# Decode attention scores as sixteen 128-key products in place of eight 256-key products

## The diff under test

A half's 512 keys in each of four row groups are multiplied as four products of 128 keys, one to each column group, so that a step has 16 products on all sixteen 32x32 tiles; before, it had two products of 256 keys in each row group, on eight tiles. The scores take four banks of 128 columns; there is one such buffer, and the first score step of a half now waits for the exponential of the half before. Each query row's keys now lie on all four column groups' partitions in four banks, and the copies between partition halves behind the reduction go. ScalarE copies the turned probabilities in one operation instead of four. The step lists of the three engines are reordered.

```diff
@@ -1461,9 +1461,8 @@
             Lo2, mxo, fw, gl2, w2 = (sm2[:, o:o + 2] for o in (48, 50, 52, 54, 56))
             m1, nM, gl, rw, nmb = (sm2[:, o:o + 1] for o in (58, 59, 60, 61, 62))
             eo, we = (sm2[0:32, o:o + 1] for o in (64, 65))
-            mxa, mxb = sm2[:, 74:75], sm2[:, 75:76]
             gm1, g128 = wsT[0:1, 2, 0:32], wsT[0:1, 1, :]
-            sc_ = lambda h: PB[:, 2 * (h % 2):2 * (h % 2) + 2, 0:256]
+            scores = PB[:, 0:4, 0:P]
             hp = (slice(0, 64), slice(64, 128))
             NH = 2 * NS
             NB = 10
@@ -1472,15 +1471,15 @@
             chain = ("Z", "U", "H", "G", "O")
 
             PE_PAIR = (
-                "S00 S01 Z0 MA U0 PT- S02 H0 S03 S04 PV- X1 S05 Y1 S06 S07 Z1 S08 S09 U1 X2 S10 H1 Y2 S11 PT0 S12 OO "
-                "X3 PV0 Y3 S13 S14 S15 X4 AK TA Y4 S16 S17 TB S18 X5 S19 Y5"
+                "MA Z0 PT- U0 S00 S01 S02 S03 X1 H0 PV- S04 Y1 Z1 S05 S06 X2 U1 Y2 H1 S07 S08 S09 X3 OO Y3 S10 S11 S12 "
+                "AK X4 S13 PT0 Y4 S14 S15 TB TA X5 S16 S17 S18 Y5 S19 PV0"
             ).split()
             DVE_PAIR = (
-                "T02 T03 T04 MA T05 T06 H0 LV T07 T08 T09 Y1 T10 MX0 T11 G0 T12 D H1 Y2 T13 T14 T15 G1 T16 Y3 T17 T18 "
-                "T19 AK Y4 T20 T21 MX1"
+                "T02 T03 MA LV T04 T05 T06 H0 T07 Y1 G0 T08 T09 T10 Y2 H1 MX0 T11 T12 T13 Y3 T14 T15 T16 AK Y4 T17 D "
+                "T18 T19 T20 T21 MX1 G1"
             ).split()
             ACT_PAIR = (
-                "Z0 U0 PT- MA X1 Z1 U1 X2 EX0 PT0 OO X3 X4 TA X5 TB Y5 EX1"
+                "Z0 U0 MA PT- X1 Z1 X2 U1 X3 EX0 OO X4 PT0 X5 TB Y5 TA EX1"
             ).split()
 
             def pair_plan(words):
@@ -1501,11 +1500,11 @@
             wp = lambda k: (0, "WP", k)
             pv = lambda s: (NH - 1, "PV", s)
             PE_PLAN = pair_plan(PE_PAIR)
-            PE_PLAN = PE_PLAN[:4] + [(0, "GT", 0)] + PE_PLAN[4:-1] + [wp(0)] + rec("Z0") + PE_PLAN[-1:] + rec("U0") + [fc(1), (NH - 1, "PT", 0)] + \
-                rec("H0") + [fc(2)] + rec("Z1") + [pv(0), pv(1)] + rec("U1") + [pv(2), fc(4)] + rec("H1") + [pv(3)] + rec("OO") + [fc(6), wp(1)]
+            PE_PLAN = PE_PLAN[:4] + [(0, "GT", 0)] + PE_PLAN[4:-4] + rec("Z0") + PE_PLAN[-4:] + rec("U0") + [fc(1), (NH - 1, "PT", 0)] + \
+                rec("H0") + [fc(2), wp(0)] + rec("Z1") + [pv(0), pv(1)] + rec("U1") + [pv(2), fc(4)] + rec("H1") + [pv(3)] + rec("OO") + [fc(6), wp(1)]
             ACT_PLAN = pair_plan(ACT_PAIR)
             i = ACT_PLAN.index((0, "rw", "X2"))
-            ACT_PLAN = ACT_PLAN[:i] + [(0, "GT", 0)] + ACT_PLAN[i:-2] + rec("Z0") + ACT_PLAN[-2:] + rec("U0") + [(NH - 1, "PT", 0)] + rec("Z1") + \
+            ACT_PLAN = ACT_PLAN[:i] + [(0, "GT", 0)] + ACT_PLAN[i:-1] + rec("Z0") + ACT_PLAN[-1:] + rec("U0") + [(NH - 1, "PT", 0)] + rec("Z1") + \
                 [fc(3)] + rec("U1", "OO") + [(0, "RT", 0)]
             DVE_PLAN = pair_plan(DVE_PAIR) + [fc(1), fc(2)] + rec("H0") + [fc(3)] + rec("G0") + [fc(4)] + rec("H1") + [fc(5), fc(6)]
 
@@ -1679,15 +1678,14 @@
                         elif what == "S":
                             if h == 0 and g == 0:
                                 pe.wait_ge(sv_done, 1)
-                            if g == 0 and h >= 2:
-                                pe.wait_ge(xe_done, h - 1)
+                            if g == 0 and h >= 1:
+                                pe.wait_ge(xe_done, h)
                             pe.wait_ge(kt_done, NB * h + g + 1)
-                            k = KTr[:, (NB * h + g) % 4].rearrange("p (s c) t -> p c s t", c=2)
-                            for c in range(2):
-                                for q in (0, 2, 1, 3):
-                                    o = 2 * (q // 2) + c
-                                    mm = pe.matmul(PB[qp[o], 2 * (h % 2) + q % 2, 0:256], Q4[qp[q], g, :], k[qp[q], c], start=(g == 0), stop=(g == NB - 1),
-                                                   skip_group_check=True, tile_position=(32 * q, 32 * o))
+                            k = KTr[:, (NB * h + g) % 4].rearrange("p (s c) t -> p c s t", c=4)
+                            for c in range(4):
+                                for q in range(4):
+                                    mm = pe.matmul(PB[qp[c], q, 0:P], Q4[qp[q], g, :], k[qp[q], c], start=(g == 0), stop=(g == NB - 1),
+                                                   skip_group_check=True, tile_position=(32 * q, 32 * c))
                             mm.then_inc(kt_used, 1)
                         elif what == "PT":
 
@@ -1715,7 +1713,7 @@
                                 pe.drain().then_inc(ol_full, 1)
                         elif what == "WP":
 
-                            pe.wait_ge(xe_done, NH - 1)
+                            pe.wait_ge(xe_done, NH)
                             pe.wait_ge(s_wo[g], 32)
                             for hf in range(2):
                                 pe.matmul(PB[:, hf, :], mixT[:, g, 0:P], wo[:, g, hf * 512:(hf + 1) * 512], start=(g == 0), stop=False)
@@ -1802,18 +1800,14 @@
                             act.wait_ge(nm_done, h + 1)
                             if h:
                                 act.wait_ge(pp_full, h)
-                            act.activation(prb.rearrange("p (s q c) -> p q s c", s=8, q=2), sc_(h).rearrange("p q (s c) -> p q s c", s=8),
+                            act.activation(prb.rearrange("p (s q t) -> p q s t", s=4, q=4), scores.rearrange("p q (s t) -> p q s t", s=4),
                                            ACT.Exp, bias=nmb, scale=SCALE, accum_out=L16[:, h:h + 1]).then_inc(xe_done, 1)
                         elif what == "PT":
 
                             act.wait_ge(pp_full, h + 1)
                             if h:
                                 act.wait_ge(pg_free, 2 * h)
-                            t4 = PB[:, 4, :].rearrange("p (s w m) -> p s w m", s=4, w=2)
-                            for w in range(2):
-                                for e in range(2):
-                                    op = act.activation(PT[hp[w], :, e * 64:(e + 1) * 64], t4[hp[e], :, w, :], ACT.Identity)
-                            op.then_inc(pp_done, 1)
+                            act.activation(PT, PB[:, 4, :].rearrange("p (s m) -> p s m", s=4), ACT.Identity).then_inc(pp_done, 1)
                         elif what == "GT":
                             act.wait_ge(sv_io, 32)
                             act.wait_ge(gr_full, 1)
@@ -1935,12 +1929,7 @@
                             turn(NB * h + g)
                         elif what == "MX":
                             dve.wait_ge(kt_used, NB * (h + 1))
-                            dve.tensor_reduce(mxa, sc_(h), AX.XY, ALU.max)
-                            dve.drain()
-                            dve.tensor_copy(mxb[0:64], mxa[64:128])
-                            dve.tensor_copy(mxb[64:128], mxa[0:64])
-                            dve.drain()
-                            dve.tensor_tensor(mx16[:, h:h + 1], mxa, mxb, ALU.max)
+                            dve.tensor_reduce(mx16[:, h:h + 1], scores, AX.XY, ALU.max)
                             dve.drain()
                             dve.tensor_scalar(nmb, mx16[:, h:h + 1], -SCALE, n8[:, h // 2:h // 2 + 1], ALU.mult, ALU.add).then_inc(nm_done, 1)
                         elif what == "FC" and g == 1:
```

## The program it belongs to

```python
def mla_decode_attention(q_nope, q_pe, ckv, kpe, w_uk, w_uv, ckv_pool, kpe_pool, page_table):
    ckv_past = ckv_pool[page_table].reshape(B, -1, KV_LORA)      # KV_LORA = 256
    kpe_past = kpe_pool[page_table].reshape(B, -1, MLA_ROPE)     # MLA_ROPE = 64
    q_abs = jnp.einsum('blhd,rhd->blhr', q_nope, w_uk)
    s_past = (jnp.einsum('blhr,bpr->bhlp', q_abs, ckv_past)
              + jnp.einsum('blhd,bpd->bhlp', q_pe, kpe_past)).astype(F32) * ATTN_SCALE
    ...
    p = jax.nn.softmax(jnp.concatenate([s_past, s_new], axis=-1), axis=-1).astype(ckv.dtype)
    o_lat = (jnp.einsum('bhlp,bpr->blhr', p[..., :P], ckv_past)
             + jnp.einsum('bhlm,bmr->blhr', p[..., P:], ckv))
    return jnp.einsum('blhr,rhd->blhd', o_lat, w_uv)
```

## Where the time went without the edit

| | |
|---|---|
| time, median of 3 runs | 1949.25 us (1948.19 to 1949.55) |
| span of the profiled execution | 1938.0 us |
| PE busy | 1833.1 us, 95% |
| PE weight loads busy | 1141.3 us, 59% |
| DVE (VectorE) busy | 894.3 us, 46% |
| ACT (ScalarE) busy | 512.0 us, 26% |
| score products, L1689: first to last start | 610.9 to 1792.2 us, in two layers |
| score products, busy | 199.0 us, x5120, 385 ns each |
| turning of keys, L1870, busy | 203.4 us, x316, 680 ns each |

### Profiler output for the unedited kernel

How to read it: one execution, slowest core, us unless ns; L and a number is a source line. 1 busy time by engine, 2 the same in 40 slices (tenths; PEclk the granted TensorE clock), 3 DMA queues, 4 the chain that set the end, 5 groups by cost and what they waited for, 6 DMA issues and landing times. The chain is left out here.

```text
span 1938.0 us, 45850 instructions
## 1 busy us (share of the span) xinstructions
PE 1833.1 (95%) x19344; PEld 1141.3 (59%) x19344; DVE 894.3 (46%) x1985; ACT 512.0 (26%) x1186; POOL 181.6 (9%) x175
## 2 busy tenths in 40 slices
PE   3999999999999899999969999999999989999998
PEld 2565666666665566654436656766666656666543
DVE  2125124223495678765230340332325857777642
ACT  3111122223331333432221110222224223343221
POOL 0010000002330300000000200000023321000000
PEclk9999999999999999999989999999999999999999
DMA  9600000000023666643155000010001147665441
GB/s 376 249 12 28 22 22 22 22 22 22 23 68 100 190 202 195 191 173 147 69 203 208 1 28 22 22 33 22 11 22 39 52 131 209 193 203 149 187 167 41
DMA packets 105543, 198.66 MB, mean 103 GB/s; under 512 B 17410, under 2 KB 87580, under 8 KB 101620
## 3 DMA queue, kind: packets, MB, share of 16 engines
q1 hardware_dynamic: 105332, 195.67, 30.6%
HBM read 182.81 MB, written 21.26 MB: 105 GB/s over the span
## 5 line engine op out<-in xcount | busy, mean ns | idle before, releaser
L825 PE MATMUL PB<-RB,R 128*128 128x344 f32 x1632 | 493.2, 455 | 0.0
L825 PEld LDWEIGHTS PB<-RB,R 128*128 128x128 f32 x1632 | 302.0, 190 | 156.4 <-issue 15.2
L1689 PE MATMUL PB<-WUQ,Q 32*32 32x256 f32 x5120 | 199.0, 385 | 20.1 <-DVE WUQ L1870 12.0
L2074 PE MATMUL PB<-RB,R 128*128 128x512 f32 x496 | 214.9, 593 | 0.0
L1870 DVE STREAM_TRANSPOSE WUQ<-RB 128x512 f32<-128x512 f32 x316 | 203.4, 680 | 17.8 <-DMA RB<-in_cache 14.2
L2074 PEld LDWEIGHTS PB<-RB,R 128*128 128x128 f32 x496 | 93.9, 190 | 115.9 <-issue 113.8
L985 ACT ACTIVATE R<-PB 128x344 f32<-128x344 f32 x90 | 41.3, 458 | 401.8 <-PE PB L825 401.8
L1240 DVE TENSOR_TENSOR PB<-PB,CST 128x128 f32<-128x128 f32 x64 | 18.8, 295 | 222.0 <-PE PB L845 222.0
L1689 PEld LDWEIGHTS PB<-WUQ,Q 32*32 32x32 f32 x5120 | 90.0, 104 | 43.9 <-issue 27.7
L673 PE MATMUL PB<-RB,R 128*128 128x344 f32 x288 | 85.4, 460 | 1.8 <-PEq L250 1.8
L1122 DVE COPY R<-PB 128x320 f32<-128x320 f32 x16 | 7.9, 492 | 146.7 <-PE PB L684 146.7
(11 more groups left out here) (367 smaller groups left out, 2617.5 us busy)
## 6 DMA issues: line engine op xcount, KB each, us to landing
RB<-in_cache SPq DMA_DIRECT2D x512, 160.0 KB, 2.6
R<-in_w_in SPq DMA_DIRECT2D x44, 512.0 KB, 3.8
R<-in_w_ada SPq DMA_DIRECT2D x14, 1536.0 KB, 9.7
RB<-in_w_ada SPq DMA_DIRECT2D x6, 1536.0 KB, 16.6
RB<-out_x_stream SPq DMA_DIRECT2D x2, 4096.0 KB
out_x_stream<-RB SPq DMA_DIRECT2D x16, 512.0 KB
RB<-in_x_prompt SPq DMA_DIRECT2D x1, 4096.0 KB
RB<-in_w_out SPq DMA_DIRECT2D x8, 512.0 KB, 3.8
```

The source lines that it names most:

```text
L825: mm = pe.matmul(jobbank(j)[:, 0:CH], ring[:, blkno[n] % 4, k, :], hT[:, k, chunk(c)], start=(k == 0), stop=(k == KT - 1))
L1689: mm = pe.matmul(PB[qp[o], 2 * (h % 2) + q % 2, 0:256], Q4[qp[q], g, :], k[qp[q], c], start=(g == 0), stop=(g == NB - 1), skip_group_check ...
L2074: mm = pe.matmul(PB[0:n, 2 * (t % 2) + hf, :], mixT[:, k, cols(t)], wo[:, k, hf * 512:(hf + 1) * 512], start=(k == 0), stop=(k == 5))
```

## On the chip

The kernel now needs 7.3% more time.

The changed kernel takes 2093.52 us (median of four runs, 2089.06 to 2096.83) against 1949.4 us before (median of four runs): a ratio of 1.0726, 95% interval 1.0706 to 1.0747. It is 144 us slower.

What follows compares the result with a forecast made beforehand. TensorE was taken to bound the decode stage, with VectorE second. 0.2 us less on 320 score steps gave 64 us, cut by a third for waits to about 44: 1905 us predicted, 1883 to 1940 holding 8 times in 10.

Steps and rivals of the forecast that it cites:

- Issue allows about 8 to 9 ns each; I expect 0.27 us for a new step.: Decode-stage score step: 32 half-length instructions, issued every 8 to 9 ns, take 0.27 us, 0.2 us less on 320 steps.
- The forecast's 0.47 us for an old step: Decode-stage score step before the change: three back to back take 1.58 us, about 0.15 us of it tail.
- 64 us less TensorE time.: Score steps in both decode layers: 0.2 us less on 320 steps saves 64 us of TensorE time if everything overlaps.
- TensorE is the limit, VectorE the next.: Decode stage: TensorE, busy 243.00 of 260 us, sets the pace; VectorE, busy 190.83, comes second.
- A third off for new waits.: Decode stage: waits from the single score buffer and dependent operations cut the 64 us gain to about 44.
- The strongest way to the other side, 1970 us: Score steps: sixteen tiles overlap incompletely, a step stays near 0.47 us, giving 1970 us; chance of slower 0.13.
- The other term of that way: Decode stage: the single score buffer adds about 1 us at most of the 32 half sequences.
- ScalarE's and VectorE's shorter work: Decode stage: ScalarE writes turned probabilities in one operation, not four; VectorE loses copies and a maximum, perhaps 8 us a layer.

## Afterwards

### Why the prediction was wrong

The main cause of the outcome is the number of TensorE instructions, not what they compute. In float32 each product is two matmul instructions and two weight loads, so cutting a score step into sixteen products in place of eight adds 5120 matmuls and 5120 weight loads to the program. In the middle of the first decode stage, from 714 to 822 us, TensorE ran about 31.5 matmuls with their weight loads per us, before and after the change. The changed kernel stops for up to 2.6 us at most ends of a block of 256 instructions, in the middle of steps too, where the program has no wait: TensorE's waits for which the profile shows no releaser rose from 9.5 to 137.8 us. All 47 such stops of over 0.35 us from 640 to 890 us end 1.2 to 1.6 us after a DMA packet of 256 instructions has landed. Splitting the products in the old kernel on its eight tiles, with its order and two buffers, took 2080.3 us, so that 131 of the 144 us appear without anything else of the change. With the old products put back into the changed kernel it took 1961.5 us. Doubling other small products of the old kernel, 4096 more matmuls outside the scores, took 2055.5 us.

Point by point:

- *"Issue allows about 8 to 9 ns each; I expect 0.27 us for a new step."* This is the step that failed. The 8 to 9 ns came from a burst of 32 small instructions and was used as if it could be kept up. Kept up, a matmul and its weight load take 1000 / 31.5 = 32 ns, and the second half of a split of all score steps cost 31.9 ns for each added matmul. A new step of 32 matmuls therefore needs about 1.0 us of supply, while the old one, with 16, needed 0.5 us and took 0.62. Even in a burst without stops at full clock the new step is no shorter than the old one: three new steps took 1.48 us, and less 0.29 us, the length of one product, 0.40 us each; three old steps took 1.58 us, and less 0.39 us also 0.40 us each. The forecast's 0.47 us for an old step took off only 0.15 us. In the changed kernel's timeline:

```profile
616.39 1.48 PE L1687 MATMUL PB<-WUQ,Q 32*32 32x128 f32 x96
```

- *64 us less TensorE time.* The score products' busy time fell by 1.8 us, from 199.0 to 197.2.
- *TensorE is the limit, VectorE the next.* TensorE was indeed the slower engine, 243 of 260 us busy, but the prediction read its busy share as array work alone. The nearest limit beside it was not VectorE: in the best stretch of the old kernel TensorE already ran 1174 matmuls in 36 us, and the most that any kernel here ran in such a stretch is 1256. The old trace hints at that limit only by 9.5 us of waits without a releaser; the count of instructions against the time shows it.
- *A third off for new waits.* The single buffer and the new order do cost something: with the old products in place they made the kernel 12 us slower (ratio 1.0066, 1.0042 to 1.0091), with waits for the exponential and for VectorE's step of the inversion. The forecast had expected them to eat 20 of 64 us gained; there was no gain to eat.
- *The strongest way to the other side, 1970 us: tiles that share columns do not overlap, so that a step stays near its old length.* In a burst the step did stay at its old length, 0.40 us; whether the shared columns do that or the issue of 32 instructions was not separated. But a step of the old length would have left the time where it was, so this is not what cost 144 us: with products of half the length on the old eight tiles the kernel lost nearly as much, 131 us. The other term of that way, about 1 us for the single buffer in most of the 32 half sequences, came to 12 us, and that with the new order together.
- *ScalarE's and VectorE's shorter work* came true, ScalarE from 512.0 to 479.5 us busy and VectorE from 894.3 to 886.2, but the pace is TensorE's, for which both wait.

The granted clock fell as well: in three stretches from 714 to 822 us it was 0.89 to 0.96, where it had been 1.00; behind stops of 1.98 and 1.66 us it was 0.74 and then 0.50, that is 1.2 GHz. The product of probabilities and latents, which was not changed, rose from 63.5 to 80.3 us; but in the old kernel with all products split, at a clock of 0.86 to 0.95 in the same stretches, it took 65.9 us. Over the whole span TensorE's busy time grew by 35.6 us and its idle time by 117.6. How much of the busy time is the clock and how much are steps cut by a stop was not separated.

That the supply of instructions is what stops TensorE rests on five things: the stops 256 instructions or a multiple apart, the landing of a packet of 256 instructions 1.2 to 1.6 us before TensorE resumes, the absence of any releaser, the instruction queue's traffic (154 packets of 16.4 kB before, 194 after, 186 with 8192 instructions added elsewhere), and the equal rate in kernels whose steps differ. The Trainium skill, Runtime: NRT & Kernel Launch, section "Instruction fetch mechanics", says that an engine's instructions are refilled in blocks of 256 by a DMA queue of the sequencer; by that rule stops should fall every 256 instructions, and the trace agrees (128 matmuls and 128 weight loads between stops, or twice that). The same section says that the refill is mostly hidden; here it is not: the two blocks of 256 instructions looked at ran in 3.45 and 3.7 us, each with a stop behind it, and the measurement decides.

What sets the rate stays open in part. Cutting the traffic of the cache pages from some 145 to 23 GB/s shortened the changed kernel by only 29 us, so contention with the pages is a small part. The packets of instructions follow one another 3.94 us apart in the median and take only 0.9 to 1.5 us each, so most of the time between them is not transfer; in 0.95 us of one stop the DMA engines moved nothing at all, since the packet that TensorE went on with had landed some 0.4 us before the stop began. What the queue waits for between two packets no run shows.

### What to carry to other kernels

Besides array time, count TensorE's instructions in a stage: a float32 product is two matmuls and two weight loads, and if the matmuls of its busiest stretch over its length come near 31 per us, splitting a product into shorter ones costs time however well the tiles overlap. Don't price a step by a short burst; take the rate from windows of tens of us of the busiest stretch. Idle time put down to "issue", for which the profile shows no releaser, in the middle of a step, at multiples of 256 instructions, is the sign of this limit.

### What the runs showed of the hardware that was not expected

- A sustained limit of about 31.5 matmuls and as many weight loads per us, 63 instructions per us or some 4 GB/s at 64 bytes each, in the five kernels that were stopped by it (31.2 to 32.7 from 714 to 822 us). Bursts are much faster: 96 score products and their weight loads ran in 1.48 us.
- An instruction that does little array work is not cheap once that limit is reached: each added matmul of 32 columns, with its weight load, cost 109 us / 4096 = 27 ns, its array time included, though 32 of them ran in 0.45 us in a burst.
- Instructions reach TensorE in DMA packets of 256, one at a time, 3.94 us apart in the median from 714 to 822 us, each 0.9 to 1.5 us long; work resumes 1.2 to 1.6 us after one has landed.
- Halving the moving length from 256 to 128 columns and doubling the tiles did not shorten a burst's step: three steps took 1.48 us in place of 1.58, which is 0.40 us each in both when the length of one product is taken off.
- A granted clock of 0.50 behind stops of 1.98 and 1.66 us; it stayed there through the next two stops, of 0.64 and 1.02 us.
